# Weight matrices stored partition by partition, so that a load reads one run per partition

### What is the reference?

```python
def hybrid_layer(x, c, ...):                      # D_MODEL 1024, D_FF 2816
    mod = (silu(c) @ w_ada + b_ada)               # w_ada 1024 x 6144
    shift_m, scale_m, gate_m, shift_f, scale_f, gate_f = split(mod)
    h = rmsnorm(x, g_mix) * (1 + scale_m) + shift_m
    q, k, v, g_ret, x_lru, g_lru = split(h @ w_in)          # w_in 1024 x 3072
    ret_out = silu(g_ret) * headnorm(retention(rotary(q), rotary(k), v))
    lru_out = rg_lru(causal_dwconv(x_lru)) * gelu(g_lru)
    x = x + gate_m * (concat(ret_out, lru_out) @ w_out)     # w_out 1024 x 1024
    h = rmsnorm(x, g_ffn) * (1 + scale_f) + shift_f
    u, gv = h @ w_up_conv, h @ w_up_gate                    # 1024 x 2816 each
    x = x + gate_f * ((gelu(causal_dwconv(u)) * gv) @ w_down)   # 2816 x 1024
# prompt: 8 sequences of 2048; samples: 128 of one token, with states in and out
```

### What does the change do?

The host rearranges each weight matrix before the launch. For `w_ada`, `w_in`, `w_upc` and `w_upg`, the bytes that one load brings to one partition (8 chunks of 512 columns, 16 KB of float32) now lie together; for `w_out` and `w_dn` all chunks of a partition lie together. The tiles in SBUF, their contents, the loads' number, order, engine and waits stay as they are; only the source addresses differ. Before, a load's source had runs of 512 columns (2 KB), for `w_out` and `w_dn` of 1024 columns (4 KB).

```diff
-    din("w_ada", [D, 6 * D])
-    din("w_in", [D, DPROJ])
-    din("w_out", [D, D])
-    din("w_upc", [D, DFF])
-    din("w_upg", [D, DFF])
-    din("w_dn", [DFF, D])
+    din("w_ada", [128, 12, 8, 512])
+    din("w_in", [128, 6, 8, 512])
+    din("w_out", [128, 8, D])
+    din("w_upc", [128, 8 * DFF])
+    din("w_upg", [128, 8 * DFF])
+    din("w_dn", [128, NFF, D])
...
 def pool_load_ada(e, G, B, S, F, hb):
-    wv = G["w_ada"].rearrange("(kc p) n -> p kc n", p=128)
     if hb >= 4:
         e.wait_ge(S["full5"], F.up("5", "ada", ADA_BEFORE[hb]))
-    e.dma_start(out=B["wada%d" % ADA_BUF[hb]][:], in_=wv[:, :, cols(hb, 512)]).then_inc(S["d_w%d" % ADA_BUF[hb]], 16)
+    e.dma_start(out=B["wada%d" % ADA_BUF[hb]][:], in_=G["w_ada"][:, hb]).then_inc(S["d_w%d" % ADA_BUF[hb]], 16)
...
 def pool_load_up(e, G, B, S, k):
     o, w = UP_GROUPS[k]
     for kind, name in (("c", "w_upc"), ("g", "w_upg")):
-        src = G[name].rearrange("(kc p) n -> p kc n", p=128)
-        e.dma_start(out=B["w%s%d" % (kind, k)][:], in_=src[:, :, o:o + w]).then_inc(S["d_u%d" % k], 16)
+        src = G[name][:, 8 * o:8 * (o + w)].rearrange("p (kc n) -> p kc n", kc=8)
+        e.dma_start(out=B["w%s%d" % (kind, k)][:], in_=src).then_inc(S["d_u%d" % k], 16)
...
+def _chunks(w):
+
+    return np.ascontiguousarray(np.moveaxis(w.reshape(-1, 128, w.shape[1]), 1, 0))
+
+
+def _blocks(w):
+
+    c = _chunks(w)
+    return np.concatenate([c[:, :, o:o + 512].reshape(128, -1) for o in range(0, w.shape[1], 512)], axis=1)
...
-        "w_ada": f(w_ada)[0], "w_in": f(w_in)[0], "w_out": f(w_out)[0],
-        "w_upc": f(w_up_conv)[0], "w_upg": f(w_up_gate)[0], "w_dn": f(w_down)[0],
+        "w_ada": blocks(w_ada).reshape(128, 12, 8, 512), "w_in": blocks(w_in).reshape(128, 6, 8, 512),
+        "w_out": _chunks(f(w_out)[0]), "w_upc": blocks(w_up_conv), "w_upg": blocks(w_up_gate), "w_dn": _chunks(f(w_down)[0]),
```

More of the change, by code:

```diff
@@ L1599, in pool_program @@
         pool_rr(e, B, S, F, T, c)
-    wv = G["w_out"].rearrange("(kc p) n -> p kc n", p=128)
     pool_load_ada(e, G, B, S, F, 4)
@@ L1603, in pool_program @@
     for half in range(2):
-        e.dma_start(out=B["wout"][:, 4 * half:4 * half + 4, :], in_=wv[:, 4 * half:4 * half + 4, :]).then_inc(S["d_wout"], 16)
+        e.dma_start(out=B["wout"][:, 4 * half:4 * half + 4, :], in_=G["w_out"][:, 4 * half:4 * half + 4, :]).then_inc(S["d_wout"], 16)
     pool_rr(e, B, S, F, 4, c)
@@ L1611, in pool_load_ada @@
 def pool_load_ada(e, G, B, S, F, hb):
-    wv = G["w_ada"].rearrange("(kc p) n -> p kc n", p=128)
     if hb >= 4:
         e.wait_ge(S["full5"], F.up("5", "ada", ADA_BEFORE[hb]))
-    e.dma_start(out=B["wada%d" % ADA_BUF[hb]][:], in_=wv[:, :, cols(hb, 512)]).then_inc(S["d_w%d" % ADA_BUF[hb]], 16)
+    e.dma_start(out=B["wada%d" % ADA_BUF[hb]][:], in_=G["w_ada"][:, hb]).then_inc(S["d_w%d" % ADA_BUF[hb]], 16)
 def pool_load_win(e, G, B, S, j):
-    wv = G["w_in"].rearrange("(kc p) n -> p kc n", p=128)
-    e.dma_start(out=B["win%d" % j][:], in_=wv[:, :, cols(j, 512)]).then_inc(S["d_win%d" % j], 16)
+    e.dma_start(out=B["win%d" % j][:], in_=G["w_in"][:, j]).then_inc(S["d_win%d" % j], 16)
 def pool_rr(e, B, S, F, T, c):
@@ L1749, in pool_load_up @@
     for kind, name in (("c", "w_upc"), ("g", "w_upg")):
-        src = G[name].rearrange("(kc p) n -> p kc n", p=128)
-        e.dma_start(out=B["w%s%d" % (kind, k)][:], in_=src[:, :, o:o + w]).then_inc(S["d_u%d" % k], 16)
+        src = G[name][:, 8 * o:8 * (o + w)].rearrange("p (kc n) -> p kc n", kc=8)
+        e.dma_start(out=B["w%s%d" % (kind, k)][:], in_=src).then_inc(S["d_u%d" % k], 16)
 def pool_ffn(e, G, B, S, F, c):
-    wv = G["w_dn"].rearrange("(m p) n -> p m n", p=128)
     pool_rr(e, B, S, F, NT + 3, c)
@@ L1767, in pool_ffn @@
     e.wait_ge(S["cat"], NT)
-    e.dma_start(out=B["wdn_hi"][:], in_=wv[:, 8:NFF, :]).then_inc(S["d_dn0"], 16)
+    e.dma_start(out=B["wdn_hi"][:], in_=G["w_dn"][:, 8:NFF, :]).then_inc(S["d_dn0"], 16)
     e.wait_ge(S["full7"], F.up("7", "swo"))
-    e.dma_start(out=B["wdn_lo"][:], in_=wv[:, 0:8, :]).then_inc(S["d_dn1"], 16)
+    e.dma_start(out=B["wdn_lo"][:], in_=G["w_dn"][:, 0:8, :]).then_inc(S["d_dn1"], 16)
     w = V(B, "cfw").rearrange("p (m k) -> p m k", k=3)
@@ L1898 @@
                           _fm(f(b_ada)[0])], axis=1)
+    blocks = lambda a: _blocks(f(a)[0])
     shared = {
-        "w_ada": f(w_ada)[0], "w_in": f(w_in)[0], "w_out": f(w_out)[0],
-        "w_upc": f(w_up_conv)[0], "w_upg": f(w_up_gate)[0], "w_dn": f(w_down)[0],
+        "w_ada": blocks(w_ada).reshape(128, 12, 8, 512), "w_in": blocks(w_in).reshape(128, 6, 8, 512),
+        "w_out": _chunks(f(w_out)[0]), "w_upc": blocks(w_up_conv), "w_upg": blocks(w_up_gate), "w_dn": _chunks(f(w_down)[0]),
         "wr_bd": _blockdiag(f(w_r)[0]), "wi_bd": _blockdiag(f(w_i)[0]), "vfm": np.ascontiguousarray(vfm),
```

### What does the profiler show before the change?

The page is one execution under the profiler, slowest core; times in us unless marked ns, Lnnn a source line. Parts: engine busy times, 40 slices in busy tenths (PEclk is TensorE's granted clock), DMA queues, the critical chain, the costliest instruction groups (busy, mean ns, idle before and its releaser), DMA issues.

```text
span 1089.0 us, 16156 instructions; the slowest of 8 cores (1080.1 to 1089.0 us)
## 1 busy us (share of the span) xinstructions
PE 876.4 (80%) x5244; PEld 427.6 (39%) x5244; DVE 559.1 (51%) x996; ACT 429.0 (39%) x720; POOL 277.5 (25%) x387
## 2 busy tenths in 40 slices
PE   1357878889788877634369999999999899999994
PEld 0323444345344434312124444444446354444442
DVE  0142665676888556336225662466434744365622
ACT  3123665666586554224014442343322423233311
POOL 4211543454445133223022204110230102400001
PEclk9987887899899999778669999999998989999998
DMA  9999944166442452399848973310242200420024
GB/s 202 160 178 165 170 83 77 40 125 117 110 119 59 117 134 78 89 197 191 198 114 131 171 123 90 104 39 1 51 110 69 34 1 20 104 74 1 1 50 107
DMA packets 71266, 108.94 MB, mean 100 GB/s; under 512 B 10112, under 2 KB 50704, under 8 KB 71184
## 3 DMA queue, kind: packets, MB, share of 16 engines
q0 software_dynamic: 39424, 53.22, 33.3%
q1 hardware_dynamic: 31760, 54.68, 15.9%
HBM read 124.60 MB, written 21.82 MB: 134 GB/s over the span
## 4 chain that ended last, share of the span: by engine, by line
PE 53%; DVE 14%; DMA 14%; issue 9%; ACT 5%; POOL 4%; another core or an unknown queue 1%; DVEq 1%; ACTq 0%; SPq 0%; POOLq 0%
PE ps L816 14%; PE ps L791 10%; PE ps L795 10%; PE ps L563 5%; DMA sb_wada<-w_ada 4%; DMA sb_x1t<-xp 3%; PE ps L678 3%; DMA sb_s_S<-st_ret 3%; DMA o_rets<-sb_s_S 2%; PE ps L757 2%; ACT sb_ac L1068 2%; DVE sb_ac L1484 2%; DVE sb_aT L1494 2%; DVE sb_m L1201 1%
## 5 line engine op out<-in xcount | busy, mean ns | idle before, releaser
L795 PE MATMUL ps<-sb_h2T,sb_wg 128*128 128x512 bf16 x704 | 168.5, 382 | 9.3 <-DVE sb_aT L1494 8.7
L791 PE MATMUL ps<-sb_h2T,sb_wc 128*128 128x512 bf16 x704 | 172.4, 389 | 1.5 <-ACT sb_h2T L914 1.5
L1484 DVE SCALAR_TENSOR_TENSOR sb_ac<-ps,sb_vfm,sb_ac 128x511 f32<-128x511 f32 (+1 forms) x176 | 131.9, 749 | 56.4 <-ACT sb_ac L1068 39.4
L563 PE MATMUL ps<-sb_win,sb_hT 128*128 128x512 bf16 x512 | 137.9, 428 | 18.2 <-DVE sb_sg L1287 11.8
L795 PEld LDWEIGHTS ps<-sb_h2T,sb_wg 128*128 128x128 bf16 x704 | 64.6, 98 | 105.9 <-issue 41.0
L791 PEld LDWEIGHTS ps<-sb_h2T,sb_wc 128*128 128x128 bf16 x704 | 69.8, 100 | 87.0 <-issue 8.8
L816 PE MATMUL ps<-sb_wdn_hi,sb_aT 128*128 128x512 bf16 x448 | 101.9, 379 | 0.0
L1067 ACT ACTIVATE sb_ucar<-ps 128x2 f32<-128x2 f32 x88 | 15.1, 172 | 211.1 <-PE ps L791 211.1
L563 PEld LDWEIGHTS ps<-sb_win,sb_hT 128*128 128x128 bf16 x512 | 53.4, 108 | 93.8 <-issue 53.1
L1639 POOL TENSOR_TENSOR sb_h<-sb_xt,sb_sh_row 128x1024 bf16<-128x1024 f32 x28 | 68.5, 2445 | 55.7 <-DVE sb_xt L1171 55.4
L1513 DVE TENSOR_TENSOR sb_yt<-ps,sb_gate_f 128x512 f32<-128x512 f32 x32 | 21.8, 690 | 113.4 <-PE ps L816 65.3
(11 more groups left out here) (247 smaller groups left out, 1296.0 us busy)
## 6 DMA issues: line engine op xcount, KB each, us to landing
sb_wada<-w_ada POOLq DMA_DIRECT2D x12, 1024.0 KB, 24.3
sb_tab<-c_rope SPq DMA_DIRECT2D x16, 512.0 KB, 5.3
sb_xt<-x_scr SPq DMA_DIRECT2D x16, 512.0 KB, 3.7
sb_yt<-x_scr POOLq DMA_DIRECT2D x16, 512.0 KB, 5.5
yp<-sb_yt SPq DMA_DIRECT2D x16, 512.0 KB, 5.0
sb_win<-w_in POOLq DMA_DIRECT2D x6, 1024.0 KB, 61.3
sb_xt<-xp SPq DMA_DIRECT2D x12, 512.0 KB, 6.7
sb_x1t<-xp POOLq DMA_DIRECT2D x12, 512.0 KB, 6.5
```

Of the source, the lines that this page charges most:

```text
L563: i = e.matmul(ps, hT[:, kc, cols(T % 4)], B["win%d" % j][:, kc, :], start=kc == 0, stop=kc == 7)
L791: i = e.matmul(B["ps" + bu][:, :], wc[:, kc, cols(c)], B["h2T"][:, kc, :], start=kc == 0, stop=kc == 7)
L795: i = e.matmul(B["ps" + bg][:, :], wg[:, kc, cols(c)], B["h2T"][:, kc, :], start=kc == 0, stop=kc == 7)
L1484: i = e.scalar_tensor_tensor(ac[:, sh:512], B["ps" + bu][:, 0:512 - sh], B["vfm"][:, o:o + 1], ac[:, sh:512], ALU.mult, ALU.add)
```

### How fast was the old version?

| what | value |
|---|---|
| time, median of 3 runs | 1088.52 us |
| the profiled execution's own time | 1090.58 us |
| span of its slowest core (core 7) | 1089.0 us |
| TensorE busy | 876.4 us (80% of the span) |
| VectorE, ScalarE, GpSimd busy | 559.1, 429.0, 277.5 us |
| chain that ended last | PE 53%, DVE 14%, DMA 14%, issue 9%, ACT 5%, POOL 4% |
| queue that GpSimd issues to (software_dynamic) | 39424 packets, 53.22 MB, 33.3% of 16 engines |
| queue that SyncE issues to (hardware_dynamic) | 31760 packets, 54.68 MB, 15.9% of 16 engines |
| issue to landing, median: w_ada, w_in, w_out | 24.3, 61.3, 80.2 us |

### What was predicted before the run?

The prediction took waits on loads at the front and mixer's end as the bound: about 10 us from four w_ada blocks, 10 from later loads, 5 from x1t, together about 24 off 1088.5, so 1064 us, range 1046 to 1080.

### What happened to the run time?

The kernel now needs 2.2% more time.

The changed kernel took 1112.62 us (median; 1109.59 to 1131.53) against 1088.42 us before. The ratio is 1.0218, with a 95% interval of 1.0188 to 1.0249: slower by about 24 us (20 to 27 by the interval), where 24 us of gain had been forecast. The profiled execution took 1112.18 us, with a span of 1110.6 us on its slowest core (core 4). Some executions show a lower granted clock on some cores and are longer; the ratios leave out those that this disturbs most (the medians do not), and the rows of the kernel with `w_dn` in short runs are those of core 4 (clock 0.916), because its slowest core was so disturbed.

A forecast was written before the change was run, and what follows sets the result against it.

The forecast's parts named there:

- gain or lose a few: At the mixer's end, the 16.35 us load of s_S on the chain may gain or lose a few us.
- Weights transfer in 25 to 30% less time: All weight loads: longer runs were counted to take 25 to 30% off the weights' transfer time.
- a line through two points: Packet cost from 2 KB and 4 KB runs (116 and 85 ns per KB), extended below 70 at 16 KB.
- 82% of the front's traffic: Up to 45 us, the first four w_ada blocks were taken as 82% of the traffic.
- Front 20 us sooner: Front: first four w_ada blocks land about 10 us sooner; waits for w_in and the next block fall another 10.
- the prediction's way to no gain: Eight cores' reads set the rate; front gives perhaps 6 us, s_S takes them back, time stays at 1087 us.
- The addition to `x1t` loses 5 us: At the mixer's end, the 19.37 us x1t link, in the weights' queue, should lose about 5 us.
- From 566 us on TensorE is the limit: From 566 us to the end, TensorE sets the time and faster weights give nothing.

### Why was the prediction wrong?

**The cause.** Gathering the weights into long runs made a weight packet 8 to 28 KB long where it had been 1 to 2 KB (bytes written), and the loads that SyncE issues to the same 16 DMA engines had to wait behind such packets. In both kernels the two queues went packet for packet while both had work: 1459 weight packets and 1394 of SyncE's in 4.5-25 us before, 755 and 755 in 4.5-45 us after. But a turn, one packet of each on one engine, took 0.24 us before and 0.86 us after. Two SyncE loads on the critical chain paid for it: the last load of the samples' retention state rose from 16.35 to 34.60 us, and a load of `x` in the first FFN stage, not on the chain before, took 26.25 us. The stretches with these two loads lost 20.1 and 17.6 us, and the rest of the kernel gained 16. With the weights in the new place but in short runs the time came back to 1.0036 of before, and with only these two conflicts removed (the state in 8 KB runs, `w_dn` in 4 KB runs) the long runs were worth 0.9922.

The Trainium skill, "DMA: Bandwidth & Descriptors", section "Queues, rings and completion order", says that an engine goes round the queues that have work for it and takes a whole packet from one before it turns to the next. The traces of both kernels agree, 1459 to 1394 and 755 to 755.

**The step that failed.** The prediction let the load of the retention state "gain or lose a few" and put the FFN stage at nothing. The load took 18 us longer and the first FFN stage lost 17.6, because the price of a longer packet was counted for the weights alone and not for the loads that take turns with them.

**Point by point.**

- *Weights transfer in 25 to 30% less time.* Mis-sized. It rested on 85 ns per KB written, from the last 6 us of `w_dn`'s load in 4 KB runs (640-646 us), and on a line through two points that was held to go lower still. In 613-637 us of the same kernel, with that load in full flow, a KB took 102 ns (1933 packets, 3.93 MB, 104.4% of 16 engines). In the changed kernel the front took 96 ns per KB (from 116, 17% less), and `w_dn`'s stretch, with packets of 20 KB on average, 92 (613-637 us: 194 packets, 3.97 MB, 95.2%). Both queues together read 13.4 MB in 4.5-45 us (twice 5.53, and 2.29) against 12.6 before (twice 4.57, and 3.45): 6% more. That small number is what the front had to live on. The prediction took the weights for 82% of the front's traffic; 81.6% was their share of the engines' time, and of the bytes read they were 73% (twice 4.57 of 12.6 MB).
- *Front 20 us sooner, 10 by the first four blocks of `w_ada` and 10 by the loads behind them, where nothing but weights ends the waits.* The first half held: the fourth block landed at 35.9 us instead of 44.8. But the first tiles of `x` landed up to 41 us after their issue instead of 13.5, ScalarE's squares of them stood ahead of its copy of the shift row, and TensorE waited 18.1 us for that. Bringing `x` in one long load removed this wait and took the engine time from `w_ada`, with no gain (1.0187 against 1.0218, intervals that overlap). What one load gains at the front another loses: the fifth block's matmul started 5.9 us sooner, and the front gained 5 us in all. This is near the 6 us of the prediction's way to no gain; that the eight cores' reads together set that rate was not tested.
- *The addition to `x1t` loses 5 us.* It lost 10 (19.37 to 9.15 us). It sits behind weights in their own queue; why it gained twice as much was not tested.
- *The state's load may gain or lose a few.* It lost 18 us. In the trace a load of it makes 512 packets, 32 an engine, as many as the four up-weight loads beside it have (4 x 128), so with one turn against each 0.7 us weight packet it came to an end only when they did (503.6 and 503.4 us). The prediction's way to no gain named this mechanism, but priced it at the size of the front's gain and capped the loss there.
- *From 566 us on TensorE is the limit, and faster weights give nothing.* True of the weights, and a wrong conclusion: the stage also holds short loads of `x` that pass beside `w_dn`. With 8 packets an engine behind packets of up to 28 KB (about 2.6 us each, an estimate at 92 ns per KB), 8 turns make 21 us, and the load took 26. Before, it took 10 and hid under TensorE's work. With `w_dn` alone in 4 KB runs it took 8.5 us, and the time fell to 1.0086.

The wait of the front was counted as a matter of weights alone, and every other load's wait as a matter of bytes. What decided was how long the packets in the neighbouring queue are.

### What carries over to other kernels?

Before lengthening the runs of one queue's transfers, list what the other queues load in the same stretches and how many packets an engine each load needs (count them in the trace: here four short rows made one packet), and multiply by the new packet's duration: where this exceeds the slack, lengthen those loads' runs as well, or keep the big transfer's runs short there. A load off the critical chain belongs on this list too. And a price per byte from the tail of a load (85 ns per KB here) is too good; take it from a stretch in full flow (102 ns).

### What was not expected of the hardware?

The two queues advanced packet for packet while both had work, whatever the sizes: 1459 and 1394 in 4.5-25 us before (1 KB against 2.4 KB), 755 and 755 in 4.5-45 us after (7.3 KB against 3 KB), 335 and 336 in 60-75 us after (7.2 KB against 0.5 KB). An average over a stretch in which one queue runs dry, 4523 to 1526, hides this. A run was not cut: `w_dn`'s two loads went in 256 packets, one of 28 KB or 16 KB written for each partition. From 7.3 to 20 KB a packet the price per KB hardly fell any more (96 and 92 ns).
